# Two query slabs interleaved at the start of a two-layer decoder step, and memory attention one slab later

## The chip, the cores and the metric

One Trainium2 chip, eight cores, one launch. Each core takes 256 of the 2,048 prompt tokens (with the 128 before them, and 16 more that the pooling looks back on) and one of eight samples of 8 tokens. The time is that of the device, in microseconds, of the slowest core. Engines: TensorE (PE, with weight loads as PEld), VectorE (DVE), ScalarE (ACT), GpSimd (POOL), SyncE (SP, which issues the loads).

## What is computed

```python
def forward(x, ...):                                  # one prompt, eight samples
    z = rms_norm(x, norm_a[i]) @ w_in_a[i]            # layer A: pooling
    u, gp, qm, gm = jnp.split(z, ...)
    yp = pool_mixer(u_ext, pos, pool_mix_w[i], pool_scale[i]) * jax.nn.silu(gp)
    ym = memory_branch(qm, gm, mem_q_norm[i], mem_k[i], mem_v[i])
    x = x + jnp.concatenate([yp, ym], axis=-1) @ w_out_a[i]
    k, v = jnp.split(rms_norm(x, kv_norm) @ w_kv, [KV_W], axis=-1)
    ...                                               # layer B: sliding window, the same memory branch
    return x, ...

def memory_branch(qm, gm, q_gain, mk, mv):            # 4 heads into 256 memory tokens
    q = rms_norm(qm.reshape(B, T, MEM_HEADS, HEAD_DIM), q_gain)
    s = jnp.einsum('bthd,bmhd->bhtm', q, mk) * HEAD_DIM ** -0.5
    p = jax.nn.softmax(s, axis=-1)
    o = jnp.einsum('bhtm,bmhd->bthd', p, mv)
    return o.reshape(B, T, MEM_W) * jax.nn.silu(gm)

def pool_mixer(u_ext, pos, mix_w, scale):             # windows of 2, 4, 8, 16 tokens
    ...
    d = win / cnt - u_new
    ...
```

The memory keys and values are projected from 256 memory tokens, for both layers.

## The kernel before

Activations lie with features on the partitions. A weight **slab** is 1,024 features by 128 outputs (512 KB). For accuracy each slab and each input is split in two: ACT writes the high part (`high`, L822; memory slabs L826; x L830), DVE the rest (`rest`, L1043; L1048; L1053). A projection (`project`, L583) is then 24 products: eight chunks of 128 features, three passes each (high by high, rest by high, high by rest), into one of two PSUM banks of the ring Z. A memory slab (`project_memory`, L548) is 12 products of 512 columns. There are four raw slots for loads and three split slots, and slabs are split three ahead (`AHEAD`).

The order of the work is written out by hand in `STEPS`. Every engine walks the same list and does its own share of each step, so each engine's queue has the order of the list; semaphores tie the engines together. `P` names the slabs in order: the queries of memory attention in layer A (aq0, aq1), pooling inputs (au0 to au5), memory keys and values (m00 to m13), memory gates (am0, am1), pooling gates (ag0 to ag5), output (ao), then layer B. What is done with a slab's sums comes with `P` too: ACT squares and scales a query slab (`head`, L875 and L877), DVE multiplies a pooling slab by the tokens' factors (`pool_inputs`, L1112) and halves a gate (`gate_half`, L1118), ACT takes a gate's tanh (`gate_tanh`, L884).

The other steps that matter here:

- KW: products of ones by ones on PE before any data has come (L767), each as two instructions.
- SX: the token norm of x. ACT squares x in four pieces (`token_squares`, L846), DVE adds them up (`token_sums`, L1283 to L1287), PE sums over features (L593), DVE and POOL make the factor, RB (L601) spreads it over the partitions.
- HS, HX, HN: the norm of the query heads (L610, L1156, L622).
- XM: the split of the memory tokens; SM, MS, MF, MT: their norm, keys and values.
- SC, IV, TR, PV: memory attention of one unit (three blocks of tokens A0, A1, A2, the sample As). Scores on PE (L680, L649) and exponentials on ACT; IV: the reciprocal on DVE (L1220), the scaling of the weights on POOL (`norm_weights`, L1423); TR: the transpose on PE (L700, L690), which waits for POOL; PV: the values on PE (L733, L714) and the gate on DVE.
- WS: the window sums of one pooling slab on POOL (`window_sums`: two copies L1441 and L1442, one to four adds L1447, corrections L1452). There are two buffers, so a sum from the third on waits for the difference two before it.
- DF: that difference on DVE (`difference`, L1248). MX mixes them, GT finishes a gate.

SP issues the loads in one queue: gain tables, half of slab 0 (`first_in`), x by quarters of two chunks, slab 1, the early tables, slab 2, the memory tokens (`memx`), and from there slab by slab, each when its raw slot is free (`low_in`); behind slab 6 it waits for the sums of x and loads the memory rows. ACT and DVE begin with a part written out ahead of the list: slab 0 by halves, x by quarters, slab 1, all four squares, slab 2.

```python
for kind, name in STEPS:                              # on POOL
    ...
    elif kind == "IV":
        norm_weights(name)
    ...
    elif kind == "WS":
        window_sums(int(name))

if c >= 2:                                            # in window_sums(c)
    pool.wait_ge(diff_in, c - 1)
```

Of the kernel before, what the change touches and what calls it, by code (L numbers as in the profile page):

```python
# [19 lines left out]
F32 = mybir.dt.float32  # L20
# [7 lines left out]
P = 128  # L28
# [76 lines left out]
STEPS = """  # L105
KW 18 | P aq0 | XM 0 | XM 1
P aq1 | SX x | HS aq0 | XM 2 | XM 3
P au0 | RB rx | HS aq1 | HX aq0
P m00 | HN aq0 | HX aq1
P m01 | HN aq1  # L110
P m02
P m03 | SM mem | MS 0
P am0 | MF 0
P am1 | GT am0 | MT mk0
P au1 | GT am1 | SC A0 | WS 0
P au2 | IV A0 | BQ As | SC A1 | WS 1
P au3 | IV A1 | DF 0 | TR A0 | SC A2 | WS 2
P au4 | IV A2 | DF 1 | PV A0 | TR A1 | SC As | WS 3
P au5 | IV As | DF 2 | PV A1 | TR A2 | WS 4
P m10 | DF 3 | PV A2 | TR As | WS 5  # L120
P m11 | PV As
P m12 | DF 4
P m13 | MS 1
P ag0 | DF 5 | MF 1
P ag1 | GT ag0 | GH 3
P ag2 | GT ag1 | MT mk1
P ag3 | GT ag2 | MX 02
# [100 lines left out]
def build(nc, io):  # L228
    with ExitStack() as ctx:
# [89 lines left out]
        def sums_of(name):  # L319
# [15 lines left out]
            sem(n) for n in ("mem_done", "key_squares", "key_sums", "key_rstd", "keys_in", "values_in"))  # L335
        gains_in, first_in, first_high, first_low = sem("gains_in"), sems("first_in", 2), sem("first_high"), sem("first_low")
        consts_in = sem("consts_in")
# [23 lines left out]
        def loads(s):  # L361

            return s // RAW_SLOTS + (s % RAW_SLOTS > 0)

# [87 lines left out]
        def _(sp):  # L452
# [14 lines left out]
            dma(tables[:, 0:gains], io["tables"][:, 0:gains]).then_inc(gains_in, 16)  # L467
            for h in range(2):
                dma(raw[:, 0, HALVES[h]], io["w"][0, :, HALVES[h]]).then_inc(first_in[h], 16)
                load_x(h)  # L470
            load_x(2)
            load_x(3)
            load_slab(1)
            dma(tables[:, gains:early], io["tables"][:, gains:early]).then_inc(early_in, 16)
            load_slab(2)
            for q in range(4):
                two = slice(2 * q, 2 * q + 2)
                dma(memx[:, two], io["memx"][:, two]).then_inc(mem_in[q], 16)
            for s in range(3, len(SLABS)):
                load_slab(s)  # L480
                if s == 6:
                    sp.wait_ge(sums_in, SUMMED["x"])
                    dma(mem_rows, io["mem_rows"]).then_inc(rows_in, 16)
# [34 lines left out]
        def _(pe):  # L518
# [45 lines left out]
            def project(name, part=slice(0, KC)):  # L564
# [3 lines left out]
                if part.start == 0:  # L568
                    ring.wait_free(pe, name)
                    if ring is Z2:  # L570
                        H.wait_read(pe, NORMED[-1])
                    if s == 0:
                        pe.wait_ge(first_low, 1)
                    else:
                        pe.wait_ge(low_in, s + 1)
                order = [6, 7, *MIXED] if name in AO else [6, 7, 0, 1, 2, 3, 4, 5] if name in BO else list(range(KC))
                for i, kc in list(enumerate(order))[part]:
                    if name in FIRSTS:
                        wait_moving(name, kc)
                    if s == 0 and kc == HALVES[1].start:  # L580
                        pe.wait_ge(low_in, 1)
# [188 lines left out]
            for kind, name in STEPS:  # L770
# [39 lines left out]
        def _(act):  # L810
# [221 lines left out]
        def _(dve):  # L1032
# [239 lines left out]
            def token_rest(pair):  # L1272

                for kc in (2 * pair, 2 * pair + 1):
                    dve.wait_ge(xa_high, kc + 1)
                    split_rest(x_a, x[:, kc, :], tb("gain_a"), kc, xa_low)

            def token_sums():

                first, second = (attn_flat[half][:, 0:2 * NX] for half in range(2))  # L1280
                for half in range(2):
                    dve.wait_ge(x_squares, 2 * half + 2)
                    own(ve.tensor_tensor((first, second)[half], (first, second)[half], attn_flat[half][:, 2 * NX:4 * NX], ALU.add))  # L1283
                own.wait()
# [37 lines left out]
            for kind, name in STEPS:  # L1322
# [4 lines left out]
                if kind == "P":  # L1327
# [301 lines left out]
```

## Time and profile before

| | us |
|---|---|
| median of 3 runs | 303.65 |
| the runs | 303.64 to 303.8 |
| the profiled execution | 304.71 |
| its span, slowest core (6) | 302.9 |
| spans of the eight cores | 300.8 to 302.9 |

A span goes from the first to the last instruction of a core. The clock in the profile is the share of TensorE's full clock that was granted, 1.00 or 0.50 at any moment. Rows of a timeline give start, duration, engine, line, operation, result and inputs, and in brackets the idle time before and what ended it; neighbours of one kind are merged (x24), and a duration includes the drain of the last one, so that the next row may start before it ends.

### The profile page before, as it was taken

To read this page: it belongs to the slowest core of one execution; us is meant where nothing else is said; L and a number is where in the kernel's file an instruction comes from. 1 tells how busy PE (TensorE), PEld (TensorE's weight loads), DVE (VectorE), ACT (ScalarE), POOL (GpSimd) and SP (SyncE) were. 2 spreads that over 40 slices of the span, in tenths; PEclk is the share of its full clock that TensorE was granted. 3 is DMA by queue.
4 is the path that set the end of the run, shared out by engine and by line. 5 is a ranking of instruction groups with operands and counts; after the bars stand their busy time and mean duration, and the time that the engine had idled before them with its cause. 6 is when DMAs were issued, how large, how long until landed. Compare 5 with 4: busy or idle time off the path is not lost.

```text
span 302.9 us, 5205 instructions; the slowest of 8 cores (300.8 to 302.9 us)
## 1 busy us (share of the span) xinstructions
PE 293.0 (97%) x1974; PEld 266.8 (88%) x1974; DVE 191.2 (63%) x362; ACT 151.0 (50%) x313; POOL 95.2 (31%) x101
## 2 busy tenths in 40 slices
PE   8579999999999999999999999999999999999996
PEld 8469889998878998769999999998889888897996
DVE  1669546748868567573655558746576588885551
ACT  2696473565343453245435632647745558564420
POOL 0003205067797200000122154035961662331000
PEclk9979999999999999999999999999999999999999
DMA  6997995193216442314333321453224224232391
GB/s 133 309 326 196 263 330 178 55 279 112 81 62 195 138 137 73 87 55 138 104 112 135 138 71 69 141 143 136 69 72 140 71 69 139 72 115 98 103 274 57
DMA packets 14681, 41.47 MB, mean 137 GB/s; under 512 B 2968, under 2 KB 4768, under 8 KB 14528
## 3 DMA queue, kind: packets, MB, share of 16 engines
q1 hardware_dynamic: 14656, 41.14, 44.2%
q8 instruction: 16, 0.26, 0.4%
q14 instruction: 9, 0.07, 0.1%
HBM read 38.63 MB, written 2.75 MB: 137 GB/s over the span
## 4 chain that ended last, share of the span: by engine, by line
PE 92%; DMA 4%; DVE 2%; SPq 1%; ACT 0%; issue 0%
PE ps_z L583 61%; PE ps_s L548 7%; PE ps_v L733 4%; DMA raw_sb<-w 4%; PE ps_s L680 3%; PE ps_t L610 3%; PE ps_t L700 2%; PE ps_t L614 2%; PE ps_t L696 1%; PE ps_t L739 1%; PE ps_h L583 1%; PE ps_s L739 1%; PE ps_h L622 1%; SPq L465 1%; PE ps_s L649 1%; PE ps_s L667 1%
## 5 line engine op out<-in xcount | busy, mean ns | idle before, releaser
L583 PE MATMUL ps_z<-split_a_sb,slabs_sb 128*128 128x392 f32 (+2 forms) x648 | 114.7, 334 | 6.0 <-DVE split_a_sb L1053 3.3
L583 PEld LDWEIGHTS ps_z<-split_a_sb,slabs_sb 128*128 128x128 f32 x648 | 107.8, 190 | 11.0 <-issue 4.2
L583 PE MATMUL ps_z<-split_b_sb,slabs_sb 128*128 128x264 f32 (+1 forms) x576 | 85.1, 306 | 0.0
L583 PEld LDWEIGHTS ps_z<-split_b_sb,slabs_sb 128*128 128x128 f32 x576 | 81.8, 188 | 2.7 <-issue 2.3
L1043 DVE TENSOR_TENSOR slabs_sb<-raw_sb,slabs_sb 128x1024 fp32r<-128x1024 f32 x51 | 63.1, 1237 | 27.5 <-ACT slabs_sb L822 27.4
L822 ACT ACTIVATE slabs_sb<-raw_sb 128x1024 fp32r<-128x1024 f32 x51 | 53.7, 1053 | 19.2 <-PE ps_z L583 9.4
L1423 POOL TENSOR_TENSOR attn_sb<-attn_sb,inv_sb 128x512 f32<-128x512 f32 (+3 forms) x14 | 18.7, 1334 | 31.3 <-DVE inv_sb L1220 31.3
L548 PE MATMUL ps_s<-slabs_sb,split_b_sb 128*128 128x512 f32 x96 | 23.2, 396 | 0.0
L884 ACT ACTIVATE turned_sb<-gate_sb 128x392 f32<-128x392 f32 (+1 forms) x16 | 7.7, 479 | 26.6 <-DVE gate_sb L1118 26.6
L548 PEld LDWEIGHTS ps_s<-slabs_sb,split_b_sb 128*128 128x128 f32 x96 | 17.6, 188 | 3.7
L830 ACT ACTIVATE split_a_sb<-x_sb,tables_sb 128x408 fp32r<-128x408 f32 (+1 forms) x16 | 9.6, 626 | 21.6 <-DVE x_sb L1270 19.0
L1447 POOL TENSOR_TENSOR pool_area_sb<-pool_area_sb 128x423 f32<-128x423 f32 (+3 forms) x16 | 17.8, 1115 | 0.8
L1393 POOL TENSOR_TENSOR rq_b_sb<-rq_b_sb,power_sb 128x6 f32<-128x6 f32 x8 | 10.6, 1327 | 23.8 <-DVE rq_b_sb L1138 23.8
L1048 DVE SCALAR_TENSOR_TENSOR slabs_sb<-raw_sb,tables_sb,slabs_sb 128x512 fp32r<-128x512 f32 x16 | 15.1, 983 | 4.1 <-ACT slabs_sb L826 4.1
L1393 POOL TENSOR_TENSOR rstd_t_sb<-rstd_t_sb,power_sb 128x5 f32<-128x5 f32 (+2 forms) x3 | 2.9, 966 | 43.2 <-DVE e_t_sb L1095 43.2
L939 ACT ACTIVATE attn_sb<-ps_s,low_sb,rq_b_sb 128x128 f32<-128x128 f32 (+1 forms) x32 | 15.0, 478 | 1.9 <-DVE low_sb L1196 1.9
L1270 DVE TENSOR_TENSOR x_sb<-ps_z,x_sb 128x392 f32<-128x392 f32 (+1 forms) x15 | 7.6, 504 | 11.0 <-PE ps_z L583 11.0
L1465 POOL TENSOR_TENSOR sum_x_sb<-attn_sb 128x392 f32<-128x392 f32 x1 | 1.0, 1027 | 38.2 <-ACT attn_sb L890 38.2
L1190 DVE TENSOR_REDUCE top_sb<-ps_s 128x4 f32<-128x512 f32 (+1 forms) x11 | 10.3, 933 | 2.4 <-PE ps_s L680 2.2
L1118 DVE SCALAR_TENSOR_TENSOR gate_sb<-ps_z,rstd_sb 128x392 f32<-128x392 f32 (+1 forms) x16 | 7.9, 495 | 5.9 <-PE ps_z L583 5.9
L826 ACT ACTIVATE slabs_sb<-raw_sb,tables_sb 128x512 fp32r<-128x512 f32 x16 | 10.6, 715 | 2.0 <-PE ps_s L548 2.0
L1053 DVE SCALAR_TENSOR_TENSOR split_a_sb<-x_sb,tables_sb,split_a_sb 128x408 fp32r<-128x408 f32 (+1 forms) x16 | 9.7, 629 | 2.5 <-ACT split_a_sb L830 2.5
(185 smaller groups left out, 364.9 us busy)
## 6 DMA issues: line engine op xcount, KB each, us to landing
raw_sb<-w SPq DMA_DIRECT2D x59, 512.0 KB, 3.5
x_sb<-x SPq DMA_DIRECT2D x4, 408.0 KB, 7.5
y<-x_sb SPq DMA_DIRECT2D x8, 132.0 KB
gate_sb<-memx SPq DMA_DIRECT2D x4, 256.0 KB, 12.4
attn_sb<-mem_rows SPq DMA_DIRECT2D x1, 1024.0 KB, 8.7
mixw_sb<-mix SPq DMA_DIRECT2D x1, 896.0 KB, 7.1
raw_sb<-w SPq DMA_DIRECT2D x2, 256.0 KB, 5.5
km_s_sb<-mem_ks SPq DMA_DIRECT2D x1, 512.0 KB, 7.8
```

The costliest lines, as they stand in the source:

```text
L548: last = mm(ps_s[:, tile], x_m[:, xs, kc, tile * P:(tile + 1) * P], slabs[:, s % SPLIT_SLOTS, ws, HALVES[j]].rearrange("p k n -> p (k n)") ...
L583: last = mm(bank[:, 0:n], slabs[:, s % SPLIT_SLOTS, ws, kc, :], src[:, xs, kc, col:col + n], start=(i == 0 and ws + xs == 0), stop=(i == K ...
L733: last = mm(ps_v[ROWS[par], c * P:(c + 1) * P], vals, attn_t[:, i, kc, par * 2 + c, :], start=(kc == 0), stop=(kc == 1), skip_group_check= ...
L822: f(slabs[:, s % SPLIT_SLOTS, 0], raw[:, s % RAW_SLOTS], ACT.Copy).then_inc(high_in, 1)
L826: return f(slabs[:, s % SPLIT_SLOTS, 0, HALVES[j]], raw[:, s % RAW_SLOTS, HALVES[j]], ACT.Copy, scale=tb("gain_m")[:, 2 * MEM.index(SLABS[ ...
L939: last = f(attn[:, i, e, 0:2 * BLK - first], ps_s[:, e // 2, (e % 2) * 256 + first:(e % 2 + 1) * 256], ACT.Exp, bias=low[:, i, e:e + 1], s ...
L1043: ve.tensor_tensor(slabs[:, s % SPLIT_SLOTS, 1], raw[:, s % RAW_SLOTS], slabs[:, s % SPLIT_SLOTS, 0].bitcast(F32), ALU.subtract).then_inc( ...
L1048: return ve.scalar_tensor_tensor(slabs[:, s % SPLIT_SLOTS, 1, HALVES[j]], raw[:, s % RAW_SLOTS, HALVES[j]], tb("gain_m")[:, 2 * MEM.index( ...
L1190: own(ve.tensor_reduce(top[:, i, :], by_keys, AX.X, ALU.max))
L1393: return tt(a, a, power[:, 0:a.shape[1]], ALU.pow)
L1423: tt(p_, p_, r, ALU.mult).then_inc(attn_in, 1)
L1447: own(tt(dst[:, start:UW], src[:, start:UW], src[:, start - half:UW - half], ALU.add))
```

## The change

The first two slabs, aq0 and aq1, are loaded by halves between the quarters of x, and PE works on them by turns: two chunks of aq0, the same two of aq1. On ACT, au0's slab and two of the four squares stand ahead of the evictions of aq0 and aq1, the other two behind them (steps SQ). Slab am0 moves from behind the memory slabs to the place after au0, and the evictions of both are done in a step EV after RB. SX goes behind au0, HS aq0 behind am0. ag0 moves ahead of m10, and SC, IV, TR, PV and DF stand one slab later in the list; WS stays with au1 to au5 and, for the last, ag0. KW has 28 products for 18. `memx` is loaded behind slab 3, the memory rows behind slab 7.

```diff
+PAIR, LATER = ("aq0", "aq1"), ("au0", "am0")
 STEPS = """
-KW 18 | P aq0 | XM 0 | XM 1
-P aq1 | SX x | HS aq0 | XM 2 | XM 3
-P au0 | RB rx | HS aq1 | HX aq0
-P m00 | HN aq0 | HX aq1
-P m01 | HN aq1
-P m02
-P m03 | SM mem | MS 0
-P am0 | MF 0
-P am1 | GT am0 | MT mk0
-P au1 | GT am1 | SC A0 | WS 0
-P au2 | IV A0 | BQ As | SC A1 | WS 1
-P au3 | IV A1 | DF 0 | TR A0 | SC A2 | WS 2
-P au4 | IV A2 | DF 1 | PV A0 | TR A1 | SC As | WS 3
-P au5 | IV As | DF 2 | PV A1 | TR A2 | WS 4
-P m10 | DF 3 | PV A2 | TR As | WS 5
+KW 28 | P aq0 | P aq1 | SQ 2 | SQ 3 | XM 0 | XM 1
+P au0 | SX x | XM 2 | XM 3
+P am0 | RB rx | HS aq0 | EV au0 | EV am0
+P m00 | HS aq1 | HX aq0
+P m01 | HN aq0 | HX aq1
+P m02 | HN aq1 | GT am0 | SM mem
+P m03 | MS 0
+P am1 | MF 0
+P au1 | GT am1 | MT mk0 | WS 0
+P au2 | SC A0 | WS 1
+P au3 | IV A0 | BQ As | SC A1 | WS 2
+P au4 | IV A1 | DF 0 | TR A0 | SC A2 | WS 3
+P au5 | IV A2 | DF 1 | PV A0 | TR A1 | SC As | WS 4
+P ag0 | IV As | DF 2 | PV A1 | TR A2 | WS 5
+P m10 | PV A2 | TR As | GT ag0 | DF 3
 P m11 | PV As
 P m12 | DF 4
 P m13 | MS 1
-P ag0 | DF 5 | MF 1
-P ag1 | GT ag0 | GH 3
-P ag2 | GT ag1 | MT mk1
+P ag1 | DF 5 | MF 1
+P ag2 | GT ag1 | GH 3 | MT mk1
 P ag3 | GT ag2 | MX 02
 ...
@@ the loads, on SP
-            for h in range(2):
-                dma(raw[:, 0, HALVES[h]], io["w"][0, :, HALVES[h]]).then_inc(first_in[h], 16)
-                load_x(h)
+            load_half(0, 0)
+            load_x(0)
+            load_half(1, 0)
+            load_x(1)
+            load_half(0, 1)
+            load_half(1, 1)
             load_x(2)
             load_x(3)
-            load_slab(1)
+            load_slab(2)
             dma(tables[:, gains:early], io["tables"][:, gains:early]).then_inc(early_in, 16)
-            load_slab(2)
+            load_slab(3)
 ...
-                if s == 6:
+                if s == 7:
                     sp.wait_ge(sums_in, SUMMED["x"])
@@ the list, on PE
+                elif kind == "P" and name == PAIR[0]:
+                    for q in range(KC // 2):
+                        for twin in PAIR:
+                            project(twin, slice(2 * q, 2 * q + 2))
@@ ahead of the list, on ACT
-            for h in range(2):
-                act.wait_ge(first_in[h], 16)
-                f(slabs[:, 0, 0, HALVES[h]], raw[:, 0, HALVES[h]], ACT.Copy).then_inc(high_in if h else first_high, 1)
-                token_high(h)
+            half_high(0, 0)
+            token_high(0)
+            half_high(1, 0)
+            token_high(1)
+            half_high(0, 1)
+            half_high(1, 1)
             token_high(2)
             token_high(3)
-            high(1)
+            high(2)
             token_squares(0)
             token_squares(1)
-            token_squares(2)
-            token_squares(3)
-            high(2)
@@ the list, on ACT
+                    if name == AQ[0]:
+                        act.wait_ge(early_in, 16)
                     if name in NORMED:
                         head(name)
-                    elif name in GATES:
+                    elif name in GATES and name not in LATER:
                         gate_tanh(name)
 ...
+                elif kind == "EV" and name in GATES:
+                    gate_tanh(name)
+                elif kind == "SQ":
+                    token_squares(int(name))
@@ ahead of the list, on DVE (halves as on ACT)
 ...
             token_rest(2)
             token_rest(3)
-            rest(1)
-            token_sums()
             rest(2)
+            half_sums(0)
@@ the list, on DVE
+                    if name in LATER:
+                        pass
 ...
+                elif kind == "EV" and name in AU:
+                    pool_inputs(name)
+                elif kind == "EV":
+                    gate_half(name)
+                elif kind == "SQ":
+                    if name == "3":
+                        token_sums()
```

`half_sums(0)` is the first of the four additions of the squares, with the first two squares; `token_sums` now does the other three.

## Rows read from the trace of the kernel before

**Rows 1.** The chain that ended last: share of the span by engine.

```profile
PE 92%; DMA 4%; DVE 2%; SPq 1%; ACT 0%; issue 0%
```

**Rows 2.** Cores: span and mean granted clock.

```profile
core 5: 300.8 us, clock 1.000
core 6: 302.9 us, clock 0.994
core 7: 301.5 us, clock 1.000
```

**Rows 3.** Timeline of PE, core 6, from its start.

```profile
1.05 6.41 PE L767 MATMUL ps_s<-ones_sb 128*128 128x128 f32 x36 [1.05 <-DVE pool_area_sb L1291]
...
14.79 1.36 PE L583 MATMUL ps_z<-split_a_sb,slabs_sb 128*128 128x392 f32 x6 [1.03 <-DVE split_a_sb L1053]
18.15 6.10 PE L583 MATMUL ps_z<-split_a_sb,slabs_sb 128*128 128x392 f32 x24 [2.00 <-DVE slabs_sb L1043]
24.09 1.17 PE L593 MATMUL ps_v<-ones_sb,sum_x_sb 128*128 128x1 f32 x10
...
26.01 4.68 PE L583 MATMUL ps_z<-split_a_sb,slabs_sb 128*128 128x408 f32 x24
```

**Rows 4.** Windows of core 6: busy (instructions) of PE to POOL, clock, DMA share, GB/s.

```profile
16.00:24.00 8.00, 6.00 (x25) 5.86 (x25) 6.20 (x7) 8.00 (x14) 0.00 (x0) 0.79 0.88 299
...
20.00:21.00 1.00, 1.00 (x4) 1.00 (x4) 0.97 (x1) 1.00 (x2) 0.00 (x0) 0.50 1.01 414
```

**Rows 5.** Core 2: slab au0 in PE's timeline, and a window inside it.

```profile
22.87 6.25 PE L583 MATMUL ps_z<-split_a_sb,slabs_sb 128*128 128x408 f32 x24
...
24.00:26.00 2.00, 2.00 (x7) 1.96 (x6) 1.85 (x8) 2.00 (x6) 0.53 (x1) 0.50 0.94 328
```

**Rows 6.** Core 5: slab aq1 in PE's timeline.

```profile
17.31 4.55 PE L583 MATMUL ps_z<-split_a_sb,slabs_sb 128*128 128x392 f32 x24 [1.25 <-DVE slabs_sb L1043]
```

**Rows 7.** Timeline of ACT, core 6.

```profile
13.42 1.16 ACT L830 ACTIVATE split_a_sb<-x_sb,tables_sb 128x408 fp32r<-128x408 f32 x2 [1.21 <-DMA x_sb<-x]
15.78 1.06 ACT L822 ACTIVATE slabs_sb<-raw_sb 128x1024 fp32r<-128x1024 f32 x1 [1.20 <-DMA raw_sb<-w]
16.74 1.64 ACT L846 ACTIVATE attn_sb<-x_sb 128x816 f32<-128x816 f32 x2
18.29 1.64 ACT L846 ACTIVATE attn_t_sb<-x_sb 128x816 f32<-128x816 f32 x2
19.84 1.04 ACT L822 ACTIVATE slabs_sb<-raw_sb 128x1024 fp32r<-128x1024 f32 x1
20.79 0.47 ACT L875 ACTIVATE head_sq_sb<-ps_z 128x392 f32<-128x392 f32 x1
...
21.63 1.33 ACT L835 ACTIVATE split_b_sb<-gate_sb 128x256 fp32r<-128x256 f32 x4
```

**Rows 8.** Timeline of DVE, core 6: the last addition of the sums.

```profile
22.05 0.58 DVE L1287 TENSOR_TENSOR sum_x_sb<-attn_sb 128x408 f32<-128x408 f32 x1
```

**Rows 9.** Timeline of POOL, core 6: one add of WS 0, then IV As and WS 4.

```profile
50.25 0.89 POOL L1447 TENSOR_TENSOR pool_area_sb<-pool_area_sb 128x423 f32<-128x423 f32 x1
...
83.34 0.94 POOL L1423 TENSOR_TENSOR attn_sb<-attn_sb,inv_sb 32x256 f32<-32x256 f32 x1 [0.82 <-DVE inv_sb L1220]
...
84.52 4.27 POOL L1447 TENSOR_TENSOR pool_area_sb<-pool_area_sb 128x423 f32<-128x423 f32 x4
88.86 1.10 POOL L1452 TENSOR_TENSOR pool_area_sb<-pool_area_sb,tables_sb 128x16 f32<-128x16 f32 x2
```

**Rows 10.** Timeline of DVE, core 6: DF 1 and DF 2.

```profile
75.53 2.80 DVE L1248 SCALAR_TENSOR_TENSOR pool_area_sb<-pool_area_sb,tables_sb 64x408 f32<-64x408 f32 x2
...
83.19 0.61 DVE L1248 SCALAR_TENSOR_TENSOR pool_area_sb<-pool_area_sb,tables_sb 128x408 f32<-128x408 f32 x1
```

**Rows 11.** Timeline of PE, core 6: PV A1, and TR As four items later.

```profile
82.45 1.09 PE L733 MATMUL ps_v<-attn_t_sb,vm_sb 128*64 128x128 f32 x16
...
88.30 0.31 PE L690 MATMUL ps_t<-tables_sb,attn_sb 32*128 32x32 f32 x2
```

More of the change, by code:

```diff
@@ L335, in build @@
             sem(n) for n in ("mem_done", "key_squares", "key_sums", "key_rstd", "keys_in", "values_in"))
-        gains_in, first_in, first_high, first_low = sem("gains_in"), sems("first_in", 2), sem("first_high"), sem("first_low")
+        gains_in, first_in, first_high, first_low = sem("gains_in"), sems("first_in", 4), sem("first_high"), sem("first_low")
         consts_in = sem("consts_in")
@@ L361, in loads @@
         def loads(s):
-            return s // RAW_SLOTS + (s % RAW_SLOTS > 0)
+            return s // RAW_SLOTS + (s % RAW_SLOTS > 1)
         def head_blocks(name):
@@ L467, in _, with load_half @@
             dma(tables[:, 0:gains], io["tables"][:, 0:gains]).then_inc(gains_in, 16)
-            for h in range(2):
-                dma(raw[:, 0, HALVES[h]], io["w"][0, :, HALVES[h]]).then_inc(first_in[h], 16)
-                load_x(h)
+            def load_half(s, h):
+                dma(raw[:, s, HALVES[h]], io["w"][s, :, HALVES[h]]).then_inc(first_in[2 * h + s], 16)
+            load_half(0, 0)
[4 more added lines that the diff above has]
+            load_half(1, 1)
             load_x(2)
             load_x(3)
-            load_slab(1)
+            load_slab(2)
             dma(tables[:, gains:early], io["tables"][:, gains:early]).then_inc(early_in, 16)
-            load_slab(2)
+            load_slab(3)
             for q in range(4):
@@ L478, in _ @@
                 dma(memx[:, two], io["memx"][:, two]).then_inc(mem_in[q], 16)
-            for s in range(3, len(SLABS)):
+            for s in range(4, len(SLABS)):
                 load_slab(s)
-                if s == 6:
+                if s == 7:
                     sp.wait_ge(sums_in, SUMMED["x"])
@@ L571, in project @@
                         H.wait_read(pe, NORMED[-1])
-                    if s == 0:
-                        pe.wait_ge(first_low, 1)
+                    if name in PAIR:
+                        pe.wait_ge(first_low, s + 1)
                     else:
@@ L579, in project @@
                         wait_moving(name, kc)
-                    if s == 0 and kc == HALVES[1].start:
-                        pe.wait_ge(low_in, 1)
+                    if name in PAIR and kc == HALVES[1].start:
+                        pe.wait_ge(low_in, s + 1)
                     for ws, xs in PASSES:
@@ L778, in _ @@
                     project(name, slice(0, PART))
-                elif kind == "P":
+                elif kind == "P" and name == PAIR[0]:
+                    for q in range(KC // 2):
+                        for twin in PAIR:
+                            project(twin, slice(2 * q, 2 * q + 2))
+                elif kind == "P" and name not in PAIR:
                     project(name, slice(PART if ("PA", name) in STEPS else 0, KC))
@@ L962, in _, with half_high @@
             act.wait_ge(gains_in, 16)
-            for h in range(2):
-                act.wait_ge(first_in[h], 16)
-                f(slabs[:, 0, 0, HALVES[h]], raw[:, 0, HALVES[h]], ACT.Copy).then_inc(high_in if h else first_high, 1)
-                token_high(h)
+            def half_high(s, h):
+                act.wait_ge(first_in[2 * h + s], 16)
+                f(slabs[:, s, 0, HALVES[h]], raw[:, s, HALVES[h]], ACT.Copy).then_inc(high_in if h else first_high, 1)
+            half_high(0, 0)
[4 more added lines that the diff above has]
+            half_high(1, 1)
             token_high(2)
             token_high(3)
-            high(1)
+            high(2)
             token_squares(0)
             token_squares(1)
-            token_squares(2)
-            token_squares(3)
-            high(2)
             coming = len(SLABS)
@@ L1276, in token_rest, with half_sums @@
                     split_rest(x_a, x[:, kc, :], tb("gain_a"), kc, xa_low)
+            def half_sums(half):
+                dve.wait_ge(x_squares, 2 * half + 2)
+                own(ve.tensor_tensor(attn_flat[half][:, 0:2 * NX], attn_flat[half][:, 0:2 * NX], attn_flat[half][:, 2 * NX:4 * NX], ALU.add))
             def token_sums():
                 first, second = (attn_flat[half][:, 0:2 * NX] for half in range(2))
-                for half in range(2):
-                    dve.wait_ge(x_squares, 2 * half + 2)
-                    own(ve.tensor_tensor((first, second)[half], (first, second)[half], attn_flat[half][:, 2 * NX:4 * NX], ALU.add))
+                half_sums(1)
                 own.wait()
@@ L1295, in _, with half_rest @@
             dve.wait_ge(gains_in, 16)
-            for h in range(2):
-                dve.wait_ge(high_in if h else first_high, 1)
-                ve.tensor_tensor(slabs[:, 0, 1, HALVES[h]], raw[:, 0, HALVES[h]], slabs[:, 0, 0, HALVES[h]].bitcast(F32), ALU.subtract)\
+            def half_rest(s, h):
+                dve.wait_ge(high_in if h else first_high, s + 1)
+                ve.tensor_tensor(slabs[:, s, 1, HALVES[h]], raw[:, s, HALVES[h]], slabs[:, s, 0, HALVES[h]].bitcast(F32), ALU.subtract)\
                     .then_inc(low_in if h else first_low, 1)
-                token_rest(h)
+            half_rest(0, 0)
+            token_rest(0)
+            half_rest(1, 0)
+            token_rest(1)
+            half_rest(0, 1)
+            half_rest(1, 1)
             token_rest(2)
             token_rest(3)
-            rest(1)
-            token_sums()
             rest(2)
+            half_sums(0)
             def attention_tables():
@@ L1332, in _ @@
                         value_differences()
-                    if name in VALUES:
+                    if name in LATER:
+                        pass
+                    elif name in VALUES:
                         value_chunk(name)
```

## The prediction

> **What bounds the kernel now.** I read the chain that ended last first. TensorE (PE) makes up 92% of it [rows 1], so the kernel is one long PE stream and an edit is worth what it does to that stream: an idle piece taken out, an idle piece put in, or a stretch at another clock. The table of cores comes next: the slowest core 6 takes 302.9 us at a mean granted clock of 0.994, core 5, which never fell, 300.8 us at 1.000 [rows 2]. Then the PE timeline of core 6: nearly all its idle time lies before 18.15 us, while x and the first weights arrive; after it the products stand edge to edge [rows 3]. Last the windows over that stretch: around 20 us core 6 is granted half its clock (1.2 GHz in place of 2.4), and slab aq1 took 6.10 us [rows 3, 4] where core 5 needed 4.55 [rows 6]. So one such stretch costs 1.55 us.
>
> The profiled execution took 304.71 us around a span of 302.9; the median of the runs is 303.65, so 1.06 less. I make the sum as a difference and add it to the median.
>
> **The start.** Call T the moment at which the last load that aq1 needs has landed: 15.78 us on core 6, when ScalarE (ACT) starts to split its slab [rows 7]. Before, aq1 starts at T + 2.37 (18.15) and takes 4.55 at full clock; then come the sums SX and HS aq0, 26.01 - 24.09 = 1.92, and au0, 4.5 of the 4.68 that its row shows with its drain [rows 3, 6]: all this is done at T + 13.4.
>
> After, w0, w1 and x are the same bytes in another order, so the last quarter of x lands at T. PE needs 1.37 us from its landing (13.42 to 14.79) [rows 3, 7] and has 12 products of 0.19 left: the pair ends at T + 3.7. That is 3.2 earlier than T + 6.9, but PE can't use it, since ACT is now what it waits for. From T ACT does in order, start to start [rows 7]: two scalings of x 1.1, high of au0's slab 0.96, squares 0 and 1 1.55, the two evictions of aq0 0.84. Only then is aq0's bank free for au0: T + 4.5. It goes on with high of am0's slab 0.96, the evictions of aq1 0.84, squares 2 and 3 1.55 and their drain 0.1: T + 7.9. VectorE (DVE) then needs 2.70 for the remaining three additions (19.93, the squares' end, to 22.63) [rows 7, 8]. So SX, now after au0, starts at T + 10.6, although au0 is through at T + 9.0: PE waits about 0.8 before au0 and 1.5 before SX. With SX and one HS behind it, the same work is done at T + 12.5, a gain of 0.9.
>
> From this goes what ACT waits for au0's slab, which now comes right behind x. No row shows its landing. ACT took it at T + 4.06 without a wait (19.84) [rows 7]; it now wants it at T + 1.1, so the wait is between 0 and 3.0. The slab and the small table beside it are 0.66 MB; at the 299 GB/s of the window [rows 4] that is T + 2.2, a wait of 1.1, which I take as it is the nearest row. The start is then worth 0.9 - 1.1 = **0.2 us slower**, ends 0.9 faster and 2.1 slower.
>
> The other edits of the start cost nothing. KW issues ten more warm-up products, 20 more instructions; at the 0.178 us of the 36 [rows 3] they end by 11.0 us. The first three quarters, 36 products of 0.19, then run to 17.9 and the pair ends up to 0.8 later than T + 3.7, still before aq0's bank is free; without that cover it would be 0.8. On the SP queue w1 goes as two halves, one issue more, and x quarters 1 to 3 behind them: the issues are out long before the bytes land. memx moves behind slab 3; ACT wants it at T + 7.8. mem_rows waits on SP for the sums, which come at T + 10.6 in place of 22.63, T + 6.85 [rows 8]; slab 8 is queued behind it, and both are read only by SM and am1, some three memory slabs on. ACT now waits for the early tables ahead of aq0's evictions, with the rest of its chain behind it; they are in the 0.66 MB above. HS aq0, HN and the deferred evictions of au0 and am0 lie beside am0 and the memory slabs; am1, the next to want au0's bank, comes four slabs later.
>
> **The clock at the start.** On core 2 it fell after SX and HS, some 2 us of products with one or two columns: window 24 to 26 stands at 0.50 and au0 took 6.25 [rows 5]. The new order has a longer poor stretch, 1.5 idle and 1.0 of SX, right before am0. So I leave one stretch on the slowest core, term 0, ends 1.55 either way. The Trainium skill ("TensorE: Matmul & The Clock Gate", section "What's actually happening") says that the array is throttled by default and that activity releases it. By that rule the interleaved pair and the longer warm-up would keep the clock; it is the second rival.
>
> **Memory attention one slab later.** PE's work is only reordered: SC, TR and PV of A0, A1, A2 and As stand one slab down, ag0 fills the place. But POOL is a queue in the order of the steps, and the window sums (WS) stay with their slabs while IV (the scaling of the weights by the inverse) moves. Before, POOL's order is IV As, WS 4; after, WS 4, IV As. WS 4 waits for difference DF 2, which now stands behind the gate of ag0 on DVE. Behind WS 4 waits IV As, for that TR As on PE, and behind TR As the whole stream.
>
> Let S be the end of the slab (au5 before, ag0 after), 82.45 on core 6. DF 2 ends 1.35 after S (83.80) [rows 10]. WS 4 is 5.7: two copies, four adds in 4.27, two corrections in 1.10, from 84.28 to 89.96; IV As 0.94 [rows 9]; a step of 0.1 to PE. TR As can start at S + 8.1. PE reaches it at S + 5.85 (88.30 - 82.45) [rows 11], with PV A1, TR A2, the slab m10 and PV A2 between, as before. **PE waits 2.25 us** where it didn't wait. If the four adds go at the 0.89 of one that ran alone [rows 9], 0.7 less: 1.55. If DF 2 goes as slowly as DF 1 did beside POOL, 2.80 for 0.61 [rows 10], 2.2 more: 4.4. I take the row of WS 4 itself, since a memory slab's split runs beside it in both orders.
>
> IV A1 and IV A2 get behind WS 2 and WS 3 in the same way. These have two and three adds, and PE still has a whole slab of 4.5 us between the difference and the transpose, so I cost them at nothing; without that slab each would cost some 2 us. DF 3 to DF 5 and MF 1, a slab later, are wanted by MX and MT at least a slab afterwards.
>
> **Sum.** 0.2 + 0 + 2.25 = 2.45, so 303.65 + 2.45 = **306.1** (307.2 as a profiled execution).
>
> **Rivals.**
> 1. *Two stretches at half clock on one core.* PE's wait at TR As is as long as the idle time 16.15 to 18.15 us after which core 6 fell [rows 3, 4]; eight cores have a try each and the slowest counts. Against it: cores 5 and 7 had the same poor start and kept 1.000 [rows 2]. 306.1 + 1.55 = 307.65.
> 2. *The clock is kept*, by PE's fuller start: 306.1 - 1.55 = 304.55. For it: two cores of eight stay at 1.000 [rows 2]; against it: the poor stretch before am0.
> 3. *Faster: ACT and DVE keep up.* The sums are ready when au0 ends, at T + 8.2, in place of T + 10.6. Then the pair's 3.2 us is kept: 3.7 + 4.5 + 1.9 = T + 10.1 against T + 13.4, 3.3 gained, 2.25 given back: 302.6. The point is T + 8.2 for the sums; the steps of ACT and DVE worked out above [rows 7, 8] speak against it.
> 4. *No wait at TR As*, POOL being through in time, and the start as worked out: 303.85. For it: POOL is idle over much of the span; against it: WS 4 can't begin before DF 2.
>
> **Chances.** Forecast 0.42, rival 1 0.18, rival 2 0.12, rival 3 0.14, rival 4 0.14. About 0.6 us (0.2%) is what a measurement of this kernel can tell from no change. The forecast and rivals 1 and 2 are slower by more: 0.72. Rival 4 gives 0.12 for no change and, with a better start, 0.02 for faster; with rival 3 faster has 0.16. The range reaches from rival 4's side, 303.5, to rival 1, 307.7, and leaves out rival 3 and the far ends of the bounds. The likeliest sign's own range is 304.5 to 307.7.
>
> **What would show it.** In the PE timeline: aq0 and aq1 in pieces of six products, done near T + 4; au0 after a short wait on ACT; SX after au0 with a wait of 1 to 2 us on DVE's sums; am0 at either clock. Around 90 us: TR As idle some 2 us, released by POOL, with WS 4 ahead of IV As on POOL. The forecast is wrong if that idle is under 1 us, if SX doesn't wait, or if the number of stretches at 0.50 on the slowest core isn't one.

## The result, and the profile after

The changed kernel takes 307.22 us (median of 4 runs, 306.51 to 308.06), against 303.64 for the kernel before on the same chip (4 runs, 302.6 to 303.8): 1.0116 times, 95% interval 1.0087 to 1.0145. That is 3.6 us slower. Taken again, beside new runs of the kernel before (run e0 below), the ratio was 1.0077 [1.0051, 1.0103].

The cores of the profiled execution, to be held against [rows 2]; the third line is the slowest core:

```profile
core 0: 302.5 us, clock 0.994
core 1: 303.6 us, clock 0.994
core 2: 305.9 us, clock 0.989
...
core 5: 302.7 us, clock 0.994
```

Every core fell to half clock here, core 2 twice as long. One execution is a poor witness for this: in the other three runs of the same kernel 4, 3 and 5 cores had a mean clock under 0.9965. The experiments below give a steadier figure.

What TensorE (PE) of core 2 waited for longest, after the warm-up:

```profile
PE ps_t L697 <- POOL attn_sb L1464: 1.6, 1, 1.6
PE ps_v L600 <- DVE sum_x_sb L1312: 1.4, 1, 1.4
...
PE ps_z L590 <- ACT turned_sb L888: 0.5, 1, 0.5
```

The first is TR As, the second SX, the third au0 (total us, times, longest). The two long ones stand on all eight cores (1.6; 1.3 to 1.4), but for core 1, which waited 1.8 before au0 and not at SX. PE's timeline on core 2 shows where they lie; the first rows answer to [rows 3], the last two to [rows 11]:

```profile
10.08 9.65 PE L590 MATMUL ps_z<-split_a_sb,slabs_sb 128*128 128x392 f32 x48
20.21 4.70 PE L590 MATMUL ps_z<-split_a_sb,slabs_sb 128*128 128x408 f32 x24 [0.48 <-ACT turned_sb L888]
26.27 1.60 PE L600 MATMUL ps_v<-ones_sb,sum_x_sb 128*128 128x1 f32 x10 [1.36 <-DVE sum_x_sb L1312]
27.73 7.34 PE L590 MATMUL ps_z<-split_a_sb,slabs_sb 128*128 128x392 f32 x24
...
92.52 1.09 PE L740 MATMUL ps_v<-attn_t_sb,vm_sb 128*64 128x128 f32 x16
95.22 0.30 PE L697 MATMUL ps_t<-tables_sb,attn_sb 32*128 32x32 f32 x2 [1.60 <-POOL attn_sb L1464]
```

The pair (x48) runs edge to edge, SX waits, and am0 behind it takes 7.34 where a slab at full clock takes 4.55 [rows 6]. The windows of that stretch (as in [rows 4]) show why: the clock falls during SX, near 27.0 us, and is back just before 34.

```profile
24.00:26.00 2.00, 0.91 (x5) 0.57 (x4) 1.93 (x3) 0.74 (x3) 0.00 (x0) 1.00 1.05 363
26.00:28.00 2.00, 1.73 (x11) 1.73 (x12) 1.55 (x5) 1.08 (x2) 0.00 (x0) 0.76 0.79 309
28.00:30.00 2.00, 2.00 (x7) 2.00 (x7) 1.68 (x6) 2.00 (x6) 0.00 (x0) 0.50 0.85 276
...
32.00:34.00 2.00, 2.00 (x8) 2.00 (x7) 0.71 (x2) 0.00 (x0) 0.00 (x0) 0.53 0.95 283
```

What SX waits for is read on ACT, then DVE, core 2 (before: [rows 7, 8]):

```profile
15.51 1.17 ACT L841 ACTIVATE split_a_sb<-x_sb,tables_sb 128x408 fp32r<-128x408 f32 x2 [0.53 <-DMA x_sb<-x]
16.69 1.06 ACT L833 ACTIVATE slabs_sb<-raw_sb 128x1024 fp32r<-128x1024 f32 x1
17.66 1.64 ACT L857 ACTIVATE attn_sb<-x_sb 128x816 f32<-128x816 f32 x2
...
21.85 1.67 ACT L857 ACTIVATE attn_t_sb<-x_sb 128x816 f32<-128x816 f32 x2
```

```profile
23.55 1.01 DVE L1303 TENSOR_TENSOR attn_t_sb<-attn_t_sb 128x816 f32<-128x816 f32 x1 [1.18 <-ACT attn_t_sb L857]
24.59 1.01 DVE L1310 TENSOR_TENSOR attn_sb<-attn_sb,attn_t_sb 128x816 f32<-128x816 f32 x1
25.63 0.58 DVE L1312 TENSOR_TENSOR sum_x_sb<-attn_sb 128x408 f32<-128x408 f32 x1
```

From 15.51, the last quarter of x, ACT has no gap until the last squares, and DVE waits for them: the chain of the prediction, one instruction after another. And what TR As waits for, on POOL of core 2 (before: [rows 9]):

```profile
89.11 0.20 POOL L1482 COPY pool_out_sb<-pool_area_sb 128x15 f32<-128x15 f32 x1 [0.69 <-DVE pool_area_sb L1270]
...
89.39 4.41 POOL L1488 TENSOR_TENSOR pool_area_sb<-pool_area_sb 128x423 f32<-128x423 f32 x4
93.88 0.73 POOL L1493 TENSOR_TENSOR pool_area_sb<-pool_area_sb,tables_sb 128x16 f32<-128x16 f32 x2
94.56 0.60 POOL L1464 TENSOR_TENSOR attn_sb<-attn_sb,inv_sb 32x256 f32<-32x256 f32 x1
```

The window sums WS 4 wait for DF 2 (L1270), run from 89.11 to 94.56, and only then comes IV As, which frees TR As at 95.22.

### The profile page after: what moved, and what is told of

Its sections match the earlier page's. It is cut to its first block, busy times and chain, and to the rows that moved or that the text cites. A ratio compares the mean times of both kernels' runs of the same rounds, so it can differ in the third digit from the quotient of the medians.

```text
span 305.9 us, 5249 instructions; the slowest of 8 cores (302.5 to 305.9 us)
## 1 busy us (share of the span) xinstructions
PE 297.5 (97%) x1994; PEld 271.1 (89%) x1994; DVE 188.4 (62%) x363; ACT 151.0 (49%) x314; POOL 94.7 (31%) x101
## 4 chain that ended last, share of the span: by engine, by line
PE 87%; DMA 3%; DVE 2%; ACT 2%; POOL 2%; SPq 2%; issue 1%; POOLq 0%; ACTq 0%
PE ps_z L590 58%; PE ps_s L555 6%; PE ps_s L687 3%; DMA raw_sb<-w 3%; PE ps_v L740 3%; PE ps_t L617 3%; PE ps_t L621 2%; POOL pool_area_sb L1488 1%; PE ps_t L707 1%; PE ps_t L703 1%; PE ps_t L746 1%; PE ps_h L590 1%; SPq L470 1%; PE ps_s L746 1%; SPq L465 1%; PE ps_v L600 1%
## 5 line engine op out<-in xcount | busy, mean ns | idle before, releaser
L590 PE MATMUL ps_z<-split_a_sb,slabs_sb 128*128 128x392 f32 (+2 forms) x648 | 115.9, 336 | 1.2 <-DVE split_a_sb L1286 0.6
L590 PEld LDWEIGHTS ps_z<-split_a_sb,slabs_sb 128*128 128x128 f32 x648 | 109.1, 192 | 6.0 <-issue 2.3
L1065 DVE TENSOR_TENSOR slabs_sb<-raw_sb,slabs_sb 128x1024 fp32r<-128x1024 f32 x50 | 61.9, 1237 | 23.0 <-ACT slabs_sb L833 22.8
L833 ACT ACTIVATE slabs_sb<-raw_sb 128x1024 fp32r<-128x1024 f32 x50 | 52.6, 1053 | 17.9 <-PE ps_z L590 9.7
L1070 DVE SCALAR_TENSOR_TENSOR slabs_sb<-raw_sb,tables_sb,slabs_sb 128x512 fp32r<-128x512 f32 x16 | 13.5, 886 | 7.0 <-ACT slabs_sb L837 7.0
L837 ACT ACTIVATE slabs_sb<-raw_sb,tables_sb 128x512 fp32r<-128x512 f32 x16 | 10.5, 713 | 2.2 <-DMA raw_sb<-w 2.2
## 6 DMA issues: line engine op xcount, KB each, us to landing
gate_sb<-memx SPq DMA_DIRECT2D x4, 256.0 KB, 14.4
```

What stands on the lines that cost most here:

```text
L833: f(slabs[:, s % SPLIT_SLOTS, 0], raw[:, s % RAW_SLOTS], ACT.Copy).then_inc(high_in, 1)
L837: return f(slabs[:, s % SPLIT_SLOTS, 0, HALVES[j]], raw[:, s % RAW_SLOTS, HALVES[j]], ACT.Copy, scale=tb("gain_m")[:, 2 * MEM.index(SLABS[ ...
L1065: ve.tensor_tensor(slabs[:, s % SPLIT_SLOTS, 1], raw[:, s % RAW_SLOTS], slabs[:, s % SPLIT_SLOTS, 0].bitcast(F32), ALU.subtract).then_inc( ...
L1070: return ve.scalar_tensor_tensor(slabs[:, s % SPLIT_SLOTS, 1, HALVES[j]], raw[:, s % RAW_SLOTS, HALVES[j]], tb("gain_m")[:, 2 * MEM.index( ...
```

## The experiments

Each was timed beside the kernel before on the same chip. The table also splits the spans. A core's span times (1 - mean granted clock) is half the time for which it stood at half clock, and that is what it lost if PE did not have to wait afterwards anyway; the rest is its span less the clock. Both are means over all cores of the runs that a ratio compares, taken from the span and clock listed for each; a clock has three digits, which for one core is 0.15 us either way, and less in the mean.

| run | ratio to before, 95% | span less clock, change (us) | clock loss, run (before) | span of the cores that kept 0.999 or more, change (us) |
|---|---|---|---|---|
| e0 change again | 1.0077 [1.0051, 1.0103] | +2.65 | 1.37 (1.54) | +2.4 |
| e6 late part alone | 1.0049 [1.0028, 1.0071] | +1.68 | 1.67 (1.41) | +1.6 |
| e1 WS later | 1.0037 [1.0009, 1.0065] | +0.72 | 1.46 (1.41) | +0.4 |
| e2 SX later | 1.0047 [1.0026, 1.0068] | +1.89 | 0.75 (1.41) | +1.3 |
| e3 both | 0.9977 [0.9952, 1.0002] | +0.23 | 0.14 (1.41) | -0.3 |
| e4 squares first | 1.0101 [1.0083, 1.0120] | +2.37 | 1.81 (1.54) | +2.1 |
| e5 fill | 1.0075 [1.0044, 1.0107] | +3.08 | 0.86 (1.54) | +2.6 |
| e7 squares last | 1.0034 [1.0012, 1.0056] | +1.17 | 1.18 (1.54) | +0.7 |
| e8 RB later | 0.9925 [0.9908, 0.9942] | -0.53 | 0.04 (1.60) | -1.1 |
| e9 squares last, RB later | 0.9932 [0.9910, 0.9954] | -0.45 | 0.08 (1.60) | -1.0 |
| e10 both again | 0.9954 [0.9933, 0.9975] | +0.32 | 0.10 (1.60) | -0.3 |

With the old start PE often did have to wait anyway. Core 3 of the kernel before stood at half clock from 10.5 to 13.9 us, while PE was at aq0, and lost nothing by it: aq1 waits for its slab as on core 5, here until 17.77, and then takes the same 4.55 [rows 6].

```profile
17.77 4.55 PE L583 MATMUL ps_z<-split_a_sb,slabs_sb 128*128 128x392 f32 x24 [1.65 <-DVE slabs_sb L1043]
```

Of the 13 falls in the two profiles with the old start (before and e6) that lie ahead of RB, six are of this kind, at 10 to 17 us: on those cores SX comes 6.9 us after the landing of aq1's slab, as on a core that did not fall. With the new start the earliest fall in any profile is at 21 us. So the clock loss of before is counted too high and its span less the clock too low. The last column does without that: it compares cores that hardly fell, in the run (6 to 85 cores) and in before (17 to 31), and is good to some 0.2 to 0.4 us (one standard error).

**e0, the change again.** No edit.

> The changed kernel as it is, beside the other runs of this group. Every theory: slower than before by 2.7 to 4.4 us, ratio 1.009 to 1.0145, a wait of 1.3 to 1.4 before SX where PE did not wait longer before au0, one of 1.6 at TR As, and half clock at am0 on most cores.

Median 306.84, and both waits on every core of its profile. The ratio, 1.0077, is below the 1.009 expected. The split is the main thing here: +2.65 us without the clock (299.40 before, 302.05 after) and 0.17 less lost to the clock, or +2.4 on the cores that kept their clock, where the mean of all cores is 2.5 longer. Either way the change costs next to nothing in clock; that all eight fell in the first profile was that execution.

**e6, the late part alone.** The kernel before, with memory attention one slab later and ag0 ahead of m10, and nothing else.

```diff
-P au1 | GT am1 | SC A0 | WS 0
+P au1 | GT am1 | WS 0
+P au2 | SC A0 | WS 1
 ...
-P au5 | IV As | DF 2 | PV A1 | TR A2 | WS 4
+P ag0 | IV As | DF 2 | PV A1 | TR A2 | WS 5
```

> The kernel before with the late part alone: memory attention of layer A one slab later, ag0 ahead of m10, window sums where the change has them; start untouched. Theory: the wait at TR As alone, 1.6: 305.2, ratio 1.005, PE idle 1.4 to 2.3 before that transpose. Rival A (PE's late wait is hidden, all the loss is in the start): 303.6, ratio 1.000. Rival B (all of the loss is here): 307.2, ratio 1.012.

The wait of 1.6 us is there with the old start, on all cores, on core 1 with half clock behind it (timeline of PE, then the windows):

```profile
92.27 0.31 PE L690 MATMUL ps_t<-tables_sb,attn_sb 32*128 32x32 f32 x2 [1.61 <-POOL attn_sb L1423]
92.50 4.23 PE L548 MATMUL ps_s<-slabs_sb,split_b_sb 128*128 128x512 f32 x12
```

```profile
88.00:92.00 4.00, 2.66 (x24) 1.84 (x22) 2.83 (x4) 1.14 (x2) 3.76 (x6) 1.00 0.00 0
92.00:96.00 4.00, 3.73 (x13) 3.06 (x14) 3.10 (x4) 1.45 (x3) 2.73 (x6) 0.75 0.44 131
```

A memory slab took 4.23 for 3.02. That happened on cores 0, 1 and 3. The span less clock grew by 1.68, that of the cores that kept their clock by 1.6: the wait, and no more.

**e1, window sums later.** WS 2 to WS 5 each go one step down, so that IV A1, A2 and As are ahead of them on POOL again.

```diff
-P au3 | IV A0 | BQ As | SC A1 | WS 2
+P au3 | IV A0 | BQ As | SC A1
-P au4 | IV A1 | DF 0 | TR A0 | SC A2 | WS 3
+P au4 | IV A1 | DF 0 | TR A0 | SC A2 | WS 2
 ...
-P m10 | PV A2 | TR As | GT ag0 | DF 3
+P m10 | PV A2 | TR As | GT ag0 | DF 3 | WS 5
```

> The changed kernel (307.2) with the last four window sums one step later in POOL's queue, so that the scaling of A1, A2 and As stands ahead of them again. Theory (two separate losses, one at the wait for POOL, one at the start): the wait at TR As, 1.6 in the changed kernel's trace, goes, and the stretch at half clock at am0 stays: 305.6, ratio to before 1.0065. Rival A (all of the loss is made at the start, by the clock): 307.2 +- 0.4, ratio 1.012. Rival B (all of it is made behind POOL, with further waits than the one seen): 303.6, ratio 1.000.

POOL of core 0 now takes IV As first, and PE passes TR As without a wait:

```profile
84.55 0.94 POOL L1464 TENSOR_TENSOR attn_sb<-attn_sb,inv_sb 32x256 f32<-32x256 f32 x1 [0.57 <-DVE inv_sb L1242]
...
85.72 4.26 POOL L1488 TENSOR_TENSOR pool_area_sb<-pool_area_sb 128x423 f32<-128x423 f32 x4
```

The wait before SX stays on seven cores (1.3 to 1.4; core 3 waited 1.9 before au0 instead), and half clock in au0 or am0 on 5 of 8. The ratio is below the 1.0065 expected, which was reckoned from the first measurement, 307.2. What is left, +0.72 without the clock and +0.4 in the last column, is what the new start costs by itself. With e6 that makes 2.40 of the 2.65, or 2.0 of the 2.4: within the noise the two parts add up.

**e2, SX behind am0.** A slab's work more for the sums to get ready in; RB, HS, EV and HN go with it.

```diff
-P au0 | SX x | XM 2 | XM 3
-P am0 | RB rx | HS aq0 | EV au0 | EV am0
-P m00 | HS aq1 | HX aq0
+P au0 | XM 2 | XM 3
+P am0 | SX x
+P m00 | RB rx | HS aq0 | EV au0 | EV am0
+P m01 | HS aq1 | HX aq0
 ...
```

> The changed kernel with SX behind am0 in place of au0, and RB, HS, the deferred evictions and HN each one slab later. The sums of x are then ready when PE comes to them. Theory (am0's clock falls because of the wait of 1.4 before SX together with SX): wait and fall both go, 1.4 and 1.5 to 2.8: 303.0 to 304.3, ratio 0.998 to 1.002; the wait of 1.6 at TR As stays. Rival A (SX, RB and HS with their few columns make the clock fall without any wait): only 1.4 goes, the fall moves to m00: 305.8, ratio 1.007. Rival B (the wait only moves to RB): 307.2.

The wait before SX is gone and no core falls before 88 us. But behind the wait at TR As, which was left in, the clock now falls on cores 3, 4 and 7, and the ratio, 1.0047, misses the 0.998 to 1.002 expected. PE of core 7:

```profile
29.15 1.17 PE L600 MATMUL ps_v<-ones_sb,sum_x_sb 128*128 128x1 f32 x10
...
33.74 0.76 PE L608 MATMUL ps_v<-tables_sb,rstd_t_sb 128*128 128x128 f32 x5 [0.57 <-POOL rstd_t_sb L1434]
...
91.38 0.31 PE L697 MATMUL ps_t<-tables_sb,attn_sb 32*128 32x32 f32 x2 [1.61 <-POOL attn_sb L1464]
91.62 4.60 PE L555 MATMUL ps_s<-slabs_sb,split_b_sb 128*128 128x512 f32 x12
```

**e3 and e10, both edits**, e1's and e2's together; e10 is the same kernel on another chip.

> Both edits above in one. Theory: the two losses add, so 1.6 less than the kernel with SX later: 301.4 to 302.7, ratio 0.993 to 0.997. Rival A (few columns make the clock fall): 304.2, ratio 1.002. Rival B: no more than either alone, 303.6 or above.

> The run with SX behind am0 and window sums one step later, taken again on the same chip as the two others of this call, with five rounds in place of three. Theory: the ratio to before is 0.998 within 0.002, no core falls at the start or after TR As. Rival: the absence of a fall was that chip's alone; one to three cores fall here, the time is 1.5 us longer, and the ratio is 1.002 or higher.

Neither of the two long waits is left, and in the 21 runs compared a core fell six times (168 cores in all). The ratios are 0.9977, just above the 0.993 to 0.997 expected, and 0.9954, below its 0.998 within 0.002: with both waits away the change is at or a little under before. It is mostly the clock that it wins by: the mean of all cores is 1.0 and 1.2 shorter than before, that of the cores that kept their clock 0.3 in both. Of the waits of the new order, au0 (up to 1.4) and RB (0.6 on most cores, 1.7 on core 0 of e10) are left.

**e5, fill.** Eight products of ones between au0 and SX, so that PE is busy where it waited.

```diff
-P au0 | SX x | XM 2 | XM 3
+P au0 | KW 8 | SX x | XM 2 | XM 3
```

> The changed kernel with eight products of ones by ones on PE between au0 and SX: they fill the wait with work that nobody needs. Theory (the clock falls because PE stands idle for 1.4 and then has only SX): the wait for the sums stays as long, but am0 keeps the full clock on most cores, 1.5 to 2.8 less: 304.4 to 305.7, ratio 1.003 to 1.007. Rival (SX's one-column products alone make it fall): no gain, 307.2 or up to 0.5 more.

PE of core 0:

```profile
25.84 1.95 PE L774 MATMUL ps_s<-ones_sb 128*128 128x128 f32 x16
27.63 1.17 PE L600 MATMUL ps_v<-ones_sb,sum_x_sb 128*128 128x1 f32 x10
28.66 4.52 PE L590 MATMUL ps_z<-split_a_sb,slabs_sb 128*128 128x392 f32 x24
...
93.34 0.31 PE L697 MATMUL ps_t<-tables_sb,attn_sb 32*128 32x32 f32 x2 [1.61 <-POOL attn_sb L1464]
93.58 4.53 PE L555 MATMUL ps_s<-slabs_sb,split_b_sb 128*128 128x512 f32 x12
```

The mechanism is as expected: with the hole filled, SX and am0 run at full clock on all eight cores. The size was missed: no gain. The fill takes 1.79 (25.84 to 27.63) where the wait was 1.36 on core 2 of the first profile, 0.43 more, as is the span less clock against e0 (0.2 in the last column), and behind TR As the clock fell on six of eight cores, where in the profiles of the change and of e0 it fell on none of sixteen.

**e4, squares first.** All four squares of x ahead of au0's slab and the evictions on ACT.

```diff
-            high(2)
             token_squares(0)
             token_squares(1)
+            token_squares(2)
+            token_squares(3)
+            high(2)
 ...
```

> The changed kernel with all four squares of x ahead of au0's slab and the evictions, as before the change. Theory (the length of ACT's and DVE's chain from the landing of x sets SX, whatever its order): au0 starts 1.5 later, at T + 6.1, SX does not wait, and is done within 0.4 of where it was: 307.2 +- 0.6, ratio 1.010 to 1.0145; PE's wait of 2.3 or so now stands before au0, and the half clock falls on au0. Rival (the split of the squares is what costs, as it delays the sums): the wait before SX goes without another, 1.4 and the fall of 1.5 with it: 304.3, ratio 1.002.

PE of core 5:

```profile
21.34 6.25 PE L590 MATMUL ps_z<-split_a_sb,slabs_sb 128*128 128x408 f32 x24 [2.52 <-DVE slabs_sb L1065]
27.43 1.17 PE L600 MATMUL ps_v<-ones_sb,sum_x_sb 128*128 128x1 f32 x10
```

The wait moves from SX to au0 (1.5 to 2.5 us) and SX comes no sooner. So it isn't the place of the squares that costs the time, but the length of the chain on ACT and DVE behind the last quarter of x.

**e7, squares last.** e3, and in it all four squares behind the evictions (their first addition on DVE moves with them).

```diff
-            token_squares(0)
-            token_squares(1)
-KW 28 | P aq0 | P aq1 | SQ 2 | SQ 3 | XM 0 | XM 1
+KW 28 | P aq0 | P aq1 | SQ 0 | SQ 1 | SQ 2 | SQ 3 | XM 0 | XM 1
 ...
```

> The kernel with both edits (window sums and SX later, 303.0), with all four squares behind the evictions of aq0 and aq1. Theory (in that kernel ACT's two squares still hold up aq0's evictions, for which PE waits 1.3 before au0, while the sums have 2 us in hand since SX stands behind am0): the wait before au0 shrinks to 0 to 0.5, SX doesn't wait: 302.1, ratio 0.994. Rival (the chain of ACT and DVE is no longer by then, so SX or RB waits instead): 303.0, ratio 0.998.

au0 starts at once on seven cores, but the sums, and with them the factor that POOL makes, come later, and RB waits. PE of core 0:

```profile
34.84 0.76 PE L608 MATMUL ps_v<-tables_sb,rstd_t_sb 128*128 128x128 f32 x5 [1.68 <-POOL rstd_t_sb L1433]
...
36.57 5.47 PE L555 MATMUL ps_s<-slabs_sb,split_b_sb 128*128 128x512 f32 x12
```

Half clock follows on 5 of 8 cores (a memory slab in 5.47 for 3.02). The ratio is 1.0034, for 0.994 expected and 0.9977 in e3: the rival's case, a wait one place further on, but with the clock behind it.

**e8 and e9, RB one memory slab later**, in e3 and in e7.

```diff
-P m00 | RB rx | HS aq0 | EV au0 | EV am0
-P m01 | HS aq1 | HX aq0
-P m02 | HN aq0 | HX aq1 | GT am0 | SM mem
+P m00
+P m01 | RB rx | HS aq0 | EV au0 | EV am0
+P m02 | HS aq1 | HX aq0 | SM mem
+P m03 | HN aq0 | HX aq1 | GT am0 | MS 0
 ...
```

> SX behind am0 and window sums one step later, as in the run with both, and in addition RB, HS, EV, HX and HN one memory slab later. Theory: the 0.57 us that TensorE waited at RB for GpSimd's factor goes, nothing takes its place, no half clock on any core, and the ratio to before is that of the run with both (0.998) less 0.5 / 304: 0.996. Rival: the evictions of au0 and am0, now a slab later, hold a bank that am1 wants, or the heads' norm is late for the scores, so that a wait of 0.5 us or more appears at am1 or at SC A0 and the ratio is 0.998 or higher.

> As the run with RB one memory slab later, and all four squares of x behind the head evictions. Theory: in the run with all squares last the loss lay at RB alone (1.7 us of wait and the half clock behind it); with a memory slab between, RB finds its factor ready, the 1.3 us of wait before au0 is gone as well, no core falls, and the ratio is 0.992 to 0.995, lower than that of the run with RB later alone. Rival: the squares' place is not what costs the time before au0 (its slab lands late instead), so the wait before au0 stays at 1 us or more and the ratio equals that of the run with RB later alone within 0.002.

e8 takes 301.99 us (6 runs, 301.88 to 302.07) and beats both kernels, 0.9925 to before. PE of core 3, its slowest:

```profile
21.24 9.01 PE L590 MATMUL ps_z<-split_a_sb,slabs_sb 128*128 128x408 f32 x48 [1.59 <-ACT turned_sb L888]
30.08 1.17 PE L600 MATMUL ps_v<-ones_sb,sum_x_sb 128*128 128x1 f32 x10
31.11 5.71 PE L555 MATMUL ps_s<-slabs_sb,split_b_sb 128*128 128x512 f32 x24
36.66 0.71 PE L608 MATMUL ps_v<-tables_sb,rstd_t_sb 128*128 128x128 f32 x5
```

Of the waits of the new order one is left, 0.2 to 1.6 before au0 on seven cores, and no core fell in any of the six runs. The gain over e10 on the same chip is 0.9 us where 0.5 was expected; the RB wait, expected at 0.57, is 0.8 in the mean of e10's own cores (0.6 to 1.7), which is most of it. e9 fell into its range but not below e8. The wait before au0 is gone (on core 5, 96 products edge to edge), and a shorter one before m00 on DVE took its place (0.3 on most cores, 0.8 on core 5, there with half clock behind it):

```profile
28.42 1.17 PE L600 MATMUL ps_v<-ones_sb,sum_x_sb 128*128 128x1 f32 x10
30.39 7.35 PE L555 MATMUL ps_s<-slabs_sb,split_b_sb 128*128 128x512 f32 x24 [0.80 <-DVE slabs_sb L1068]
```

## Why the prediction came out as it did

The forecast was 306.1 and slower; measured were 307.2 and 306.8.

**The late part.** Place, cause and order were as worked out: WS 4 ahead of IV As on POOL, started by DF 2 behind ag0, PE idle at TR As on all cores. The size was 1.6 for 2.25, which is the near end given. On core 2 POOL's pieces were shorter: WS 4 from 89.11 to 94.56 is 5.45 for 5.7, and IV As 0.60 for 0.94. Corrections took 0.73 for the two, for 1.10 in [rows 9]. e6 has the term alone, at +1.6 to +1.7; e1 shows that the order on POOL is its cause, since with IV As ahead the wait is gone.

**The start.** The chain on ACT and DVE held to a tenth: from the splitting of au0's slab to SX 9.5 us were predicted, and on core 2 it is 26.27 - 16.69 = 9.58. The wait for the slab itself was mis-sized: priced at 1.1, it is 0 on core 2, where ACT goes straight on at 16.69, and 0 to 1.2 on the others, 0.5 in the mean. That alone would make the term 0.4 faster, 0.9 - 0.5; yet the start costs 0.4 to 0.7 in e1, inside the ends given. "The last quarter of x lands at T" is not what failed, as far as the profiles tell: as the mean of the cores, ACT took the last load that aq1 needs at 14.98 and 14.35 us in the two profiles with the old order of loads, and at 14.4 to 15.1 in the eleven with the new, 14.65 in their mean. What failed lies behind the start. From RB to the end core 5 takes 302.7 - 31.92 = 270.8 us, where the 300.8 - 28.42 = 272.4 of before, less am0 (4.5), with one HS (0.8) and the 1.6 of TR As, would make 270.3. The price of 4.5 for am0 is wrong there, and that of nothing for moving ag0. Core 5 before, then after:

```profile
41.06 8.74 PE L583 MATMUL ps_z<-split_a_sb,slabs_sb 128*128 128x392 f32 x48
49.64 0.60 PE L560 MATMUL ps_t<-tables_sb,gate_sb 128*128 128x128 f32 x4
```

```profile
80.29 4.55 PE L590 MATMUL ps_z<-split_a_sb,slabs_sb 128*128 128x392 f32 x24
84.77 1.09 PE L740 MATMUL ps_v<-attn_t_sb,vm_sb 128*64 128x128 f32 x16
```

Before, am0 and am1 stand in a row and take 8.58, 4.3 each, so that is what am0 gives back where it leaves. ag0, one of three that took 12.87 from 95.63 to 108.50 (4.3 each), takes 4.5 in its new place. These are 0.2 each, and most of the half microsecond. The term is then 0.9 - 0.5 - 0.5, 0.1 slower, or 0.3 with the 0.7 that the cores of e1's profile waited for the slab: near the 0.4 of its last column, and near the 0.2 forecast. That it came so near is luck: a wait for au0's slab priced 0.6 too high made up for 0.5 that was left out behind the start.

**The clock.** Term 0 was right in the mean: all cores of e0 are 2.5 longer than before, those that kept their clock 2.4. "One stretch on the slowest core" was right in four of the eight runs of the changed kernel, in which that core had 0.994; in the other four it had 0.989, which on core 2 of the first profile was one stretch twice as long. Its place was right too: the cores of the first profile fell in SX or am0, but for core 1, in au0. The Trainium skill ("TensorE: Matmul & The Clock Gate", section "What's actually happening") says that activity releases the throttle. By that rule the fuller pair would have kept the clock; it did not: a wait and ten one-column products came after it, and the clock fell there. With the wait filled (e5) or away (e2, e8) no core fell there in the profiles, the ten products still in place; in e8 48 cores in 6 runs kept the clock throughout. The trace agrees with the rule only as long as the poor stretch behind the dense one is looked at too.

**The rivals.** Rival 1, a second stretch behind TR As, gave 307.65, near the first measurement; but its place was empty in both profiles of the changed kernel, so the number came about otherwise: in the first profile core 2's time went at the start. Its mechanism is real: e2, e4, e5 and e6 show it on 3, 5, 6 and 3 of 8 cores. Rival 2 did not come about, rival 3 fell with the chain on ACT and DVE (e4), rival 4 with the 1.6 us.

**The sum.** 0.2 + 0 + 2.25 = 2.45 against some +0.4, +0.1 and +1.6 on the cores that kept their clock, or +0.7, -0.2 and +1.7 by the other columns: 2.1 to 2.2, with +2.5 for the whole in e0. The late part was 0.65 too dear and the start 0.2 to 0.5 too cheap, so the sum came out nearer than its parts. The +3.6 of the first measurement is 1.1 more than e0's; for 0.7 of that the kernel before is the cause, with 303.64 there and 304.4 beside e0.

## What to carry to other kernels

When steps of a written order are moved, follow each engine's queue in the new order and ask what stands ahead of the instruction that PE waits for; here a sum of 5.5 us got ahead of a product of weights of 0.6, and to put it back was to move four steps one line down in the list. A wait of one to two microseconds on a dense engine has two prices, its length and the clock behind it, and to close one hole only may move the fall to the next: the holes are worth closing together. To judge the clock take the mean over cores and runs, not one profile, and ask what comes behind the stretch: here a fall cost nothing where the next slab had not landed yet.

## What was not expected of the hardware

The same 1.6 us wait at TR As was followed by half clock on 0 of 16 cores in the two profiles of the change, and on 6 of 8 in e5, whose only edit lies 60 us earlier. In e10 core 0 waited 1.7 us at RB and kept 0.999, while in e7 all eight cores waited 1.7 there and five fell. In e8 core 3 waited 1.59 before au0 and kept 1.000, while core 1 of the first profile waited 1.8 there and fell. What decides it is open; no run here separates it. In the rows shown here the fall comes after a wait (0.8 us in e9, 1.4 or more elsewhere) or behind SX's ten one-column products, not in an edge-to-edge stretch.
